# Expert rows through DRAM tables: indirect transfers in place of one-hot products for seven of eight jobs

## What was changed

The normed x is stored to a DRAM table (normed_rows, 256 rows). For jobs 1 to 7 a small product gives the token number of each slot (from_row), GpSimd issues an indirect DMA that fetches the 128 rows of 4 KB into xg_rows, and eight TensorE transposes turn them into place. The results of jobs 0 to 6 are scaled by the gate and written by an indirect DMA, one row for each slot, to another DRAM table (result_rows: one row for each token's first expert, one for its second, and 128 spare rows for empty slots), whose first 512 rows are zeroed before the experts begin. In the last job the 512 rows are loaded in four parts of 128 and added to x by VectorE. Job 0 still gathers with one-hot products, and job 7 still scatters with them. The loop over the middle jobs has a constant count now, and the second round stands in an If behind it. ScalarE waits before job 0 until normed_rows is stored.

```diff
-CHOOSE = 6
+CHOOSE = 4
+LATE = NE - 1
+SPARE = 2 * S
...
+        table = sb("table", [P, A, 3, JOBS])
+        cur = sb("cur", [P, A, 4])
+        from_row = sb("from_row", [P, 1], I32)
+        to_row = sb("to_row", [P, 1], I32)
...
+            g.dma_start(ids[:], token_ids).then_inc(s["in_ids"], 16)
...
+            nc.gpsimd.memset(zeros[:], 0.0).then_inc(s["zeros_ready"], 1)
+            g.wait_ge(s["zeros_ready"], 1)
+            for n in range(2 * A):
+                g.dma_start(result_rows[P * n:P * (n + 1), :].rearrange("p (b c) -> p b c", c=P),
+                            zeros[:].unsqueeze(1).broadcast_to([P, D // P, P])).then_inc(s["zeros_stored"], 16)
+            g.wait_ge(s["zeros_stored"], 32 * A)
+
+            for a in range(A):
+                g.wait_ge(s["xn_ready"], 7 + a)
+                g.dma_start(normed_rows[P * a:P * (a + 1), :], xn_v[:, a, :]).then_inc(s["normed_stored"], 16)
+
+            g.wait_ge(s["normed_stored"], 32)
+            for j in range(LATE):
+
+                g.wait_ge(s["from_ready"], j + 1)
+                if j:
+                    g.wait_ge(s["gather_psum"], 2 * j + 2)
+                g.indirect_dma_start(xg_rows[:], None, normed_rows[:, :],
+                                     bass.IndirectOffsetOnAxis(ap=from_row[:, 0:1], axis=0))\
+                    .then_inc(s["rows_gathered"], 16)
+
+                g.wait_ge(s["slot_ready"], j + 1)
+                g.wait_ge(s["y_rows_done"], 2 * j + 2)
+                g.indirect_dma_start(result_rows[:, :], bass.IndirectOffsetOnAxis(ap=to_row[:, 0:1], axis=0),
+                                     y_rows[:], None).then_inc(s["rows_stored"], 16)
+
+            g.wait_ge(s["rows_stored"], 16 * LATE)
+            g.wait_ge(s["gather_psum"], 2 * NE)
+            for n in range(2 * A):
+                if n >= 2:
+                    g.wait_ge(s["part_added"], n - 1)
+                g.dma_start((xg_rows, y_rows)[n % 2][:], result_rows[P * n:P * (n + 1), :])\
+                    .then_inc(s[f"part_loaded{n % 2}"], 16)
...
+            def gather_rows(j):
+
+                pe.wait_ge(s["rows_gathered"], 16 * j)
+                for b in range(2):
+                    for i in range(4):
+                        k = 4 * b + i
+                        ins = turn(pB[:, 1 + b, P * i:P * (i + 1)], xg_rows[:, P * k:P * (k + 1)], i == 0)
+                    ins.then_inc(s["gather_psum"], 1)
+
+            def slots(j, rows):
+
+                pe.wait_ge(s["first_cur"], 1)
+                pe.wait_ge(s["pick_ready"], j + 1)
+                if not rows:
+                    for a in range(A):
+                        turn(B7[:, P * a:P * (a + 1)], pick[:, a, :].bitcast(F32), a == 0)
+                for a in range(A):
+                    ins = mm(B7[:, S:S + 2], pick[:, a, :].bitcast(F32), cur[:, a, 1:3], start=(rows and a == 0),
+                             stop=True, skip_group_check=True)
                 ins.then_inc(s["slot_psum"], 1)
 
-            def scatter(j, half, last=False):
-
-
-                pe.wait_ge(s["y_lo_done"], 2 * j + half + 1)
-                if half and not last:
-                    pe.wait_ge(s["added"], 4 * j + 2)
-                for a in range(A):
-                    o = pA[:, a, :] if last else pB[:, 1 + a, :]
-                    for n, src in enumerate((y_hi, y_lo)):
-                        ins = mm(o, spread[:, a, :], src[:, 512 * half:512 * (half + 1)], start=(n == 0), stop=(n == 1))
+            def next_rows(j):
+
+                pe.wait_ge(s["pick_ready"], j + 1)
+                for a in range(A):
+                    ins = mm(B7[:, S + 4:S + 5], pick[:, a, :].bitcast(F32), tok[:, a:a + 1], start=(a == 0),
+                             stop=True, skip_group_check=True)
+                ins.then_inc(s["from_psum"], 1)
+
+            def scatter(j, half):
+
+
+                pe.wait_ge(s["y_lo_done"], 2 * (j - LATE) + half + 1)
+                for a in range(A):
+                    o = pA[:, a, :] if half else pB[:, 1 + a, :]
+                    for n, src in enumerate((hT_hi, hT_lo)):
+                        ins = mm(bank_as(o, 4, P), spread[:, a, :], y_half(src, half), start=(n == 0), stop=(n == 1))
                     ins.then_inc(s["scatter_psum"], 1)
 
-            def job(j, first=False, last=False):
+            def job(j, first=False, late=False, last=False):
                 for kind, c, at, n in expert_order:
                     if kind == "gate":
                         pe.wait_ge(s["silu_done"], D0 + NCX * j + c)
@@ -832,8 +902,10 @@
                         pe.wait_ge(s["act_done"], D0 + NCX * j + c)
                     if kind == "down":
                         pe.wait_ge(s["aT_lo_done"], T0 + NCX * j + c + 1)
-                        if c == 0 and not first:
-                            pe.wait_ge(s["y_lo_done"], 2 * j)
+                        if c == 0 and not first and not late:
+                            pe.wait_ge(s["y_rows_done"], 2 * j)
+                        if c == 0 and late:
+                            pe.wait_ge(s["y_rows_done"], 2 * LATE)
                     for q in range(n):
                         m = EX0 + at + q
                         if kind == "gate" and c == 0 and q % 2 == 0:
@@ -850,26 +922,30 @@
                                 for k in range(4):
                                     ins = turn(B4[:, P * k:P * (k + 1)], ex_act[:, P * k:P * (k + 1)], k == 0)
                                 ins.then_inc(s["aT_psum"], 1)
-                        if at + q == 3 and not first:
-                            scatter(j - 1, 0)
-                        if at + q == 9 and not first:
-                            scatter(j - 1, 1)
                         if at + q == 14:
-                            slots(j)
+                            slots(j, not late)
+                        if at + q == 30 and not late:
+                            next_rows(j + 1)
                         if at + q == 71 and not last:
-                            pe.wait_ge(s["added"], 4 * j) if not first else None
-                            gather(j + 1)
+                            gather(j + 1) if late else gather_rows(j + 1)
+                if late:
+                    if not last:
+                        pe.wait_ge(s["xg_lo_done"], 2 * j + 4)
+                    scatter(j, 0)
+                    scatter(j, 1)
+                    if not last:
+                        pe.wait_ge(s["added"], 4 * (j - LATE) + 4)
 
             keep_going(2)
             gather(0)
             job(0, first=True)
+            with pe.Fori(1, LATE) as j:
+                job(j)
             middle = load_middle_jobs(pe)
-            with pe.Fori(0, middle) as i:
-                job(i + 1)
-            job(middle + 1, last=True)
-            pe.wait_ge(s["added"], 4 * middle + 4)
-            scatter(middle + 1, 0)
-            scatter(middle + 1, 1, last=True)
+            with pe.If(middle > 0):
+                with pe.Fori(LATE, LATE + NE) as j:
+                    job(j, late=True)
+            job(middle + LATE, late=True, last=True)
...
+            def output_rows(j, first):
+
+                eng.wait_ge(s["slot_ready"], j + 1)
+                if not first:
+                    eng.wait_ge(s["rows_stored"], 16 * j)
+                for half in range(2):
+                    f(y_rows[:, 512 * half:512 * (half + 1)], pA[:, 2 + half, :], ACT.Copy,
+                      scale=gslot).then_inc(s["y_rows_done"], 1)
...
                     if t == 14:
                         split_to(EX0 + t + 1 + AHEAD, j)
-                        eng.wait_ge(s["slot_psum"], j + 1)
-                        if not first:
-                            eng.wait_ge(s["y_lo_done"], 2 * j)
-                        f(spread[:], bank_as(B7, A, P), ACT.Copy)
-                        f(gslot, B7[:, S:S + 1], ACT.Copy).then_inc(s["slot_ready"], 1)
+                        if late:
+                            eng.wait_ge(s["slot_psum"], j + 1)
+                            f(spread[:], bank_as(B7, A, P), ACT.Copy)
+                            f(gslot, B7[:, S:S + 1], ACT.Copy).then_inc(s["slot_ready"], 1)
...
+            eng.wait_ge(s["normed_stored"], 32)
...
+                link(stt(t1, hot2, float(S), wide(tok_spare), ALU.mult, ALU.add))
+                for r in range(ROUNDS):
+                    tt(dests[:, :, NE * r:NE * (r + 1)], t1, keys[:, :, NE * r:NE * (r + 1)], ALU.subtract)
...
+            def choose_first():
+
+                for a in range(A):
+                    ins = ts(pick[:, a, :], cst[:, IOTA, :], keys[:, a, 0:1], None, ALU.is_equal)
+                ins.then_inc(s["pick_ready"], 1)
+                gate_table()
+                ins = nc.vector.tensor_copy(cur[:, :, 0:3], table[:, :, :, 0])
+                ins.then_inc(s["first_cur"], 1)
...
+            def add_half(j, half):
+                for a in range(A):
```

(152 more changed lines are left out.)

## The program it belongs to

```python
def swiglu(h, wg, wu, wd):
    return (jax.nn.silu(h @ wg) * (h @ wu)) @ wd

def moe_swiglu(h, router_w, wg, wu, wd):          # h: (1, 256, 1024)
    logits = (h @ router_w).astype(jnp.float32)
    top_val, top_idx = lax.top_k(logits, TOP_K)   # TOP_K = 2, 8 experts of width 3584
    top_w = jax.nn.softmax(top_val, axis=-1)
    gates = jnp.sum(jax.nn.one_hot(top_idx, N_EXPERTS) * top_w[..., None], axis=-2)
    y = jnp.zeros_like(h)
    for e in range(N_EXPERTS):
        y = y + gates[..., e:e + 1] * swiglu(h, wg[e], wu[e], wd[e])
    return y
...
        h = rms_norm(x, ffn_norm_g[layer])
        x = x + moe_swiglu(h, router_w[j], expert_w_gate[j], expert_w_up[j], expert_w_down[j])
```

## Baseline

| what | value |
|---|---|
| time, median of 3 runs | 1660.3 us (1657.51 to 1660.48) |
| profiled execution | span 1658.7 us |
| TensorE products (PE) | 1614.0 us busy, 97% |
| TensorE weight loads (PEld) | 1334.0 us busy, 80% |
| VectorE (DVE) | 1300.6 us busy, 78% |
| ScalarE (ACT) | 1104.2 us busy, 67% |
| GpSimd (POOL) | 7.5 us busy |
| DMA | 454.91 MB, mean 274 GB/s |
| chain that ended last | PE 90%, DVE 5%, ACT 3%, issue 2% |

### Its profile

One profiled execution on the slowest core, in us unless ns is written; L12 is line 12 of the kernel. 1 busy time (PEld: TensorE's weight loads), 2 busy tenths in 40 slices (PEclk: granted clock), 3 DMA queues, 4 the chain that ended last, 5 costly groups with the idle time before them and its releaser, 6 DMA issues.

```text
span 1658.7 us, 23931 instructions
## 1 busy us (share of the span) xinstructions
PE 1614.0 (97%) x7787; PEld 1334.0 (80%) x7787; DVE 1300.6 (78%) x1582; ACT 1104.2 (67%) x1373; POOL 7.5 (0%) x17
## 2 busy tenths in 40 slices
PE   6999999999999999999999999999999999999998
PEld 5877878888888776888888888888888888888887
DVE  4865655455586566988988988988988988988987
ACT  5557454344565645877777777777777777777775
POOL 1000000000000000000000000000000000000000
PEclk9999999999999999999999999999999999999999
DMA  8534545555353355998998998998998998998991
GB/s 306 194 127 127 176 154 180 199 179 179 127 172 131 129 177 191 340 391 318 350 396 318 348 393 316 353 389 319 351 392 318 350 395 318 354 390 315 363 380 63
DMA packets 204624, 454.91 MB, mean 274 GB/s; under 512 B 13752, under 2 KB 15936, under 8 KB 204528
## 3 DMA queue, kind: packets, MB, share of 16 engines
q1 hardware_dynamic: 202880, 452.57, 75.5%
q0 software_dynamic: 592, 1.20, 0.3%
q10 hardware_dynamic: 1056, 0.03, 0.0%
HBM read 452.69 MB, written 1.06 MB: 274 GB/s over the span
## 4 chain that ended last, share of the span: by engine, by line
PE 90%; DVE 5%; ACT 3%; issue 2%; DMA 0%; SPq 0%; ACTq 0%; DVEq 0%
PE pA L448 73%; PE pB L448 7%; PE pB L467 3%; PE pB L801 2%; DVE w_lo L1200 1%; PE pB L824 1%; DVE hT_lo L1567 1%; ACT w_hi L897 1%; PE pA L501 1%; ACT hT_hi L1128 0%; PE pA L467 0%; DMA aqk<-mlstm_norm_g_dram 0%; DVE ex_lo L1600 0%; DVE small L1346 0%; PE pB L648 0%
## 5 line engine op out<-in xcount | busy, mean ns | idle before, releaser
L1200 DVE TENSOR_TENSOR w_lo<-raw,w_hi 128x1024 fp32r<-128x1024 f32 x570 | 667.8, 1220 | 124.7 <-ACT w_hi L897 117.9
L897 ACT ACTIVATE w_hi<-raw 128x1024 fp32r<-128x1024 f32 x570 | 577.4, 1058 | 108.5 <-PE pA L448 71.1
L448 PE MATMUL pA<-w_hi,hT_hi 128*128 128x512 f32 (+1 forms) x1376 | 542.7, 394 | 1.9 <-DVE hT_lo L1221 1.2
L448 PE MATMUL pA<-w_hi,hT_lo 128*128 128x512 f32 (+1 forms) x1376 | 534.1, 388 | 0.0
L448 PE MATMUL pA<-w_lo,hT_hi 128*128 128x512 f32 (+1 forms) x1376 | 533.2, 387 | 0.0
L448 PEld LDWEIGHTS pA<-w_hi,hT_lo 128*128 128x128 f32 x1376 | 258.8, 188 | 54.2
L448 PEld LDWEIGHTS pA<-w_hi,hT_hi 128*128 128x128 f32 x1376 | 259.1, 188 | 52.6 <-DVE hT_lo L1221 1.4
L448 PEld LDWEIGHTS pA<-w_lo,hT_hi 128*128 128x128 f32 x1376 | 259.2, 188 | 50.4 <-issue 0.2
L1200 DVE TENSOR_TENSOR w_lo<-more,w_hi 128x1024 fp32r<-128x1024 f32 x224 | 262.9, 1220 | 23.2 <-ACT w_hi L897 23.0
L897 ACT ACTIVATE w_hi<-more 128x1024 fp32r<-128x1024 f32 x224 | 230.3, 1060 | 40.7 <-PE pA L448 40.3
L448 PE MATMUL pA<-w_hi,ex_hi 128*128 128x512 f32 x448 | 175.9, 393 | 3.7 <-DVE ex_lo L1600 3.7
(11 more groups left out here) (284 smaller groups left out, 1443.0 us busy)
## 6 DMA issues: line engine op xcount, KB each, us to landing
raw<-expert_w_gate_dram SPq DMA_DIRECT2D x160, 512.0 KB, 5.8
raw<-expert_w_up_dram SPq DMA_DIRECT2D x128, 512.0 KB, 5.7
raw<-expert_w_down_dram SPq DMA_DIRECT2D x96, 512.0 KB, 5.4
raw<-w_in_dram SPq DMA_DIRECT2D x44, 1024.0 KB, 5.0
more<-expert_w_down_dram SPq DMA_DIRECT2D x88, 512.0 KB, 5.4
more<-expert_w_up_dram SPq DMA_DIRECT2D x80, 512.0 KB, 5.6
more<-expert_w_gate_dram SPq DMA_DIRECT2D x56, 512.0 KB, 5.5
toep<-expert_w_down_dram SPq DMA_DIRECT2D x40, 512.0 KB, 4.9
```

The source lines that it names most:

```text
L448: ins = mm(o, r if swap else l, l if swap else r, start=first and n == 0, stop=True, skip_group_check=True)
L897: f(w_hi[:, m % PARTS, :], raw_slot(m), ACT.Copy).then_inc(s["w_hi_done"], 1)
L1200: tt(w_lo[:, m % PARTS, :], raw_slot(m), w_hi[:, m % PARTS, :].bitcast(F32), ALU.subtract).then_inc(s["w_lo_done"], 1)
```

## Forecast, written ahead of the run

The prediction took TensorE to bound the expert stage. Gathers (18.5 us) and scatters (12.9 us) gave about 31 us, or 1629 us; with possible short weight waits and 1 or 2 us once, it predicted 1631 us, range 1624 to 1647.

## Measured

Run time went down by 1.4%.

The kernel after takes 1636.8 us (median of 4 runs, 1636.11 to 1638.95) against 1660.4 us (median of 4 runs, 1657.51 to 1662.12): 23.6 us less, a ratio of 0.9857 with a 95% interval of 0.9845 to 0.9868. The profiled execution has a span of 1636.8 us and a time of 1638.95 us, the slowest of the four; the three others had spans of 1634.0 to 1634.9 us.

A forecast was written before the change was run, and what follows sets the result against it.

The forecast's parts named there:

- The gather's term: Gathers of seven jobs on TensorE: row transposes replace 32 products, 3.52 - 0.88 = 2.64 us each, 18.5 us in all.
- The scatter's term: Scatters of seven jobs on TensorE: two groups of four products, 0.91 and 0.93 us, leave each job; 12.9 us in all.
- The small products: TensorE's token-number products come in place of the two slot-matrix transposes, at a net cost of about nothing.
- a few short waits for weights: Middle jobs: 45 MB would need 118 to 123 us on the DMA engines, against a job of about 120 us.
- The way to a slower kernel that I named: Job boundaries: row transfers queue behind weights, each stalls about 5 us, weights fall behind; near 1668 us. Slower: 0.05.
- the price of the jump: Before the last job: jumping the second round's loop, with job 0's wait for the stored table, may cost 1 or 2 us once.
- The sum: Whole kernel: the shorter TensorE queue gains about 31 us, giving 1629 us before what the DMA side may take back.

## Looking back

### Why the prediction was right in the direction and the size, and where it missed

**The main cause.** The kernel got 23.6 us faster, 1660.4 to 1636.8 us, because TensorE, 97% busy before and after, has a shorter queue: 24 of 32 instructions of each of seven gathers and all eight products of each of seven scatters are gone. With as many products put back on TensorE, while the rows still moved by indirect DMA, and without the far jump told of below, the kernel took 1661.7 us, a ratio of 1.0006 (0.9996 to 1.0016) to the kernel before. So the whole gain is queue time of TensorE, as closely as this comparison tells (0.7 us less to 2.7 us more by its interval).

**The gather's term held.** I took 3.52 - 0.88 = 2.64 us a job, 18.5 us for seven. The transposes took 0.87 us on the chain, and putting the one-hot products back made a job 2.73 us longer (120.36 to 123.09 us).

**The scatter's term held.** I took 1.84 us a job, 12.9 us for seven. Eight idle products at its place made a job 1.83 us longer and the kernel 13.4 us slower (1630.2 to 1643.7 us), although VectorE and ScalarE kept their lighter load.

**The small products were not quite nothing.** I called the token-number products and the two slot transposes even. They took 0.34 us and gave back 0.22 us, 0.12 us a job and less than 1 us in all.

**The weights kept up.** I expected a few short waits for weights, as 45 MB a job would need 118 to 123 us at the rates seen before. There were none: at 384 and 387 GB/s and a DMA share of 1.01 and 1.02 a job took 120.36 us, and the wait for split pieces stayed at 4.8 us over 700 us. Over a whole job the share of the DMA engines rose from 0.96 to 0.99 and what they moved from 354 to 376 GB/s, so the stretches above 1 did not last through a job. That leaves little room: whether the weights would keep up with a still shorter job was not tried. Without the row transfers a job took 120.39 us, so they cost the jobs nothing. The way to a slower kernel that I named, a 5 us stall for rows at each boundary, did not come: a fetch had 54.6 us and took at most 8.9 us.

**The step that failed is the price of the jump.** I gave the jump over the second round's loop, with the wait for the stored table, 1 or 2 us. The jump took 6.6 us: with the If kept but a single wait in place of the loop the kernel took 1630.2 us, and without any If 1630.1 us, against 1636.8 us. Two things make it up. TensorE stood still for 3.46 us and waited for no other engine and no transfer of data, while the instruction queues of the DMA were active. Then the granted clock was 0.50 (1.2 of 2.4 GHz), products started each 0.43 us in place of 0.227 us, and 60 products took 16.48 us instead of about 13.8 us, 2.7 us more. Together that is 6.2 of the 6.6 us. I had priced a short pause, and left out the clock.

On the pause, the Trainium skill (Runtime: NRT & Kernel Launch, Instruction fetch mechanics) says that a taken branch to a target outside the part of the code that is held on the engine has to fetch it by DMA first. The far jump agrees, with its 3.46 us and 0.05 MB on the instruction queues between 1504 and 1512 us, and so does the short jump, which shows no gap. The five jumps back to the start of a job's code show no gap either, and the instruction queue q8, which carried two packets at the far jump, carried none between 900 and 1500 us (q14 carried 25). That fits if the code of one job stays on the engine, which no run here tests. That the fetch is what TensorE stood still for is argued from the queues, not shown. On the clock, the Trainium skill (TensorE: Matmul & The Clock Gate, Part 1: The HAM clock gate) says that an idle array falls to half rate and that activity releases it; the trace agrees with 0.50 behind the pause and 1.00 again from 1516 us on.

**The sum.** I predicted a gain of 31.4 us from the queue alone. Without the far jump it was 1660.7 - 1630.2 = 30.5 us, against the median of the kernel before in that series. The far jump took 6.6 us of it. The wait for the stored table cost nothing that shows: job 0's first product of weights began at 660.33 us against 660.30 us before. The measured 1636.8 us is 5.8 us above the predicted 1631 us and inside the range of 1624 to 1647 us.

### What to carry to other kernels

When one engine is busy all along its chain, price a change by the start-to-start time of that engine's instructions and treat work taken off others as worth nothing until a wait says otherwise. Code for a case that does not occur is not free when it stands behind a branch on the main path: here it took 6.6 us once. Look for a gap released by "issue" behind each branch, and count the clock that it costs afterwards as well as the gap.

### What the runs showed of the hardware that was not expected

- A jump over the code of one loop stopped TensorE for 3.46 us, while the five jumps back to the start of a whole job's code in the same program left no such gap: TensorE's waits between 780 and 1480 us hold none released by "issue". That these two differ was seen; why was not tried. VectorE and ScalarE stood still at the far jump too, for 7.20 and 5.67 us. With the short jump these stops were gone, but how much of them was their own and how much a wait for each other is open.
- The same jump was cheaper in one execution: with the gather's products put back, TensorE's gaps were 2.43 and 1.11 us and the clock stayed at 1.00. With nearly all row transfers left out the gap was 3.12 us, the clock fell only after the products had started again, and 60 products took 15.51 us. Whether and when the clock falls thus decided over some 2.7 us.
- Executions of one kernel differ largely by the clock. With the gather's products put back, six ran from 1651.26 us at a mean granted clock of 1.000 to 1657.02 us at 0.995; the kernel before ran from 1658.02 us at 1.000 to 1662.57 us at 0.997. Its clock was not full all through in the profile either: it was 0.50 from 534 to 536 us and from 552 to 554 us, ahead of the experts.
- The profile of the kernel after has one more stretch at half clock that others lack: the first 60 products of job 0 took 15.47 us there, and 13.85 to 13.88 us in the kernel before and in all six experiments. The 1.6 us would be most of the 2.2 us by which this execution lies above its median; the others were not profiled. What set it off is open; the pause of TensorE ahead of it was 0.66 us there, and 0.65 to 0.73 us in the kernel before and in the six experiments.
